# PEER block: the shared expert list over 44 columns of picks instead of 32, made earlier

### What is the reference?

```python
q = (xn @ w_query).reshape(b, s, PEER_HEADS, PEER_QUERY)
s1 = jnp.einsum('bshd,hkd->bshk', q[..., :half], sub_keys1)
s2 = jnp.einsum('bshd,hkd->bshk', q[..., half:], sub_keys2)
v1, i1 = lax.top_k(s1, PEER_TOPK)
v2, i2 = lax.top_k(s2, PEER_TOPK)
cand = (v1[..., :, None] + v2[..., None, :]).reshape(b, s, PEER_HEADS, PEER_TOPK * PEER_TOPK)
sc, ci = lax.top_k(cand, PEER_TOPK)
eidx = i1[ci // 16] * PEER_KEYS + i2[ci % 16]
gate = softmax(sc)
act = jnp.einsum('cd,chkd->chk', xc, expert_u[ec])
y = jnp.einsum('chk,chkd->cd', gate * gelu(act), expert_v[ec])
```

### What does the change do?

The last three pairs (48 columns) go into marks and places, but the first four columns of the second pair are left out of the tally and gathered by every picker from `early_idx`, so that 44 columns are served by the list. Three pairs are routed ahead of the first dot instead of two, the list is made in columns 2 to 7 instead of 9 to 23, and there are ten raw buffers instead of eight. The first list buffer now lies where the marks by token and the spread gates were, so the first list gather waits for the gates' sums. Marks of two pairs are made in bf16 from a table of numbers; the lookup compares eight listed keys instead of reading 128 places.

```diff
-NB = 8
+NB = 10
-PLAIN = 2
+PLAIN = 1
 MERGE = SLOTS - LONE
+MP = RPAIRS - PLAIN
+TOGETHER = 4
+GROUPS = TOK // TOGETHER
+EARLY = 4
-ROUTE_AT = {0: 2, 4: 3}
+ROUTE_AT = {1: 3}
-MARK_AT = {9: 1}
-MARKS = {4: (0, 10), 8: (10, 13), 9: (13, 16)}
-TALLY_AT = {10: 0, 11: 1}
+MARK_AT = {2: 1, 3: 2}
-PLACES_AT = 14
-LOOK_AT = {15: (0, 1, 2), 16: (3, 4, 5), 18: (6, 7)}
-FIND_AT = {17: 0, 19: 1}
-CAPS_AT = 21
-SPLIT_AT = 23
-GATES_FROM = 27
-LIST_AT = (28, 31, 34, 37, 40, 43, 46, 49)
+PLACES_AT = 4
+FIND_AT = 5
+CAPS_AT = 6
+SPLIT_AT = 7
+GATES_BY_TOKEN_AT = 10
+DVE_TOKENS = {12: (24, 36), 14: (36, 48)}
+GATES_FROM, GATES_STEP = 15, 3
+GATES_OUT = 21
+LIST_AT = (22, 26, 30, 34, 38, 41, 44, 47)
-        listed = [at(f"listed{i}", kb, [P, 2, D]) for i, kb in enumerate((64, 90.5, 173, 149))]
+        listed = [at(f"listed{i}", kb, [P, 2, D]) for i, kb in enumerate((117, 90.5, 173, 125))]
...
             def gather_listed(j):
                 if j == 0:
                     pool.wait_ge(s_lists, STEP["list_indices"])
+                    pool.wait_ge(s_gall_p, 1)
...
-                if n == LONE:
+                if EARLY and n == LONE:
+                    pool.wait_ge(s_eidx, PLAIN + 1)
+                if n == LONE + EARLY:
                     pool.wait_ge(s_lists, STEP["own_indices"])
...
                 if n + 1 in LIST_AT:
                     gather_listed(LIST_AT.index(n + 1))
...
+            engine_shares()
             route(0)
             gates(0)
             route(1)
+            route(2)
+            gates(1)
...
             def tally(g):
-                for r in range(g * TOPK, (g + 1) * TOPK):
+                for r in range(max(g * TOPK, EARLY), (g + 1) * TOPK):
...
             for n in range(SLOTS):
                 expert(n)
-                if GATES_FROM <= n < GATES_FROM + BOTH // PAIRG:
-                    add_gates(n - GATES_FROM)
-                if 23 <= n < 28:
-                    matmul(bank[1][:], ones[:], xn2d[:, 0, :], True, True)
+                if GATES_FROM <= n < GATES_FROM + -(-GROUPS // GATES_STEP):
+                    c = n - GATES_FROM
+                    for g in range(c * GATES_STEP, min((c + 1) * GATES_STEP, GROUPS)):
+                        add_gates(g)
```

More of the change, by code:

```diff
@@ L209, in build @@
         iota = keep[:, 2 * P:KEEPW]
-        raw = at("raw", 0, [P, NB, 2, D])
+        raw = [at(f"raw{i}", kb, [P, 2, D]) for i, kb in enumerate((0, 8, 16, 24, 32, 40, 48, 56, 64, 141))]
         key_sb = at("key_sb", 64, [P, 2 * RH, KEYS])
@@ L266, in build @@
-        served, engine, turn_in, dups, cap, cap_off = (counts[:, i:i + 1] for i in range(6))
+        hot_b = at("hot_b", 117, [P, MP, TOPK * KEYS], BF16)
+        hot_a = at("hot_a", 129, [P, MP, TOPK * KEYS], BF16)
+        asc16 = at("asc16", 177, [P, KEYS, TOPK], BF16)
+        parts16 = at("parts16", 85.875, [P, 2, MP - 1, TOPK], BF16)
+        early_idx = at("early_idx", 75.625, [P, TOPK], U32)
+        turned = at("turned", 165, [P, MERGE, P], BF16)
+        hot_t = at("hot_t", 117, [P, GCOLS, KEYS], BF16)
@@ new lines, in build @@
+        gate_t = at("gate_t", 129, [P, 3, GROUPS, MP, TOGETHER, LISTED], BF16)
+        gate_all = at("gate_all", 88, [P, TOK, LISTED])
+        mark16 = at("mark16", 76, [P, P], BF16)
+        gate_rest = at("gate_rest", 76.25, [P, 2, GCOLS])
+        apart = at("apart", 76.625, [P, 3, MP, 2, TOPK])
+        together = at("together", 88, [P, P])
+        turn_of = at("turn_of", 88.5, [P, P])
+        spare = at("spare", 89, [P, P])
+        counts = at("counts", 89.5, [P, 8])
+        served, engine, turn_in, dups, cap, cap_off = (counts[:, i:i + 1] for i in range(6))
@@ L714, in ones_where_zero, with mark_keys @@
                 return a.activation(o, o, ACT.Relu, bias=one[:], scale=-1.0)
[L716 to L722, removed]
+            def mark_keys():
+                act.wait_ge(s_eidx, PLAIN + 1)
+                act.wait_ge(s_lut, 8)
+                act.wait_ge(s_sc, RPAIRS)
+                for i in range(ACT_MARKS):
                     for s, marks in enumerate((hot_a, hot_b)):
-                        marked(marks[:, i, :], parts[:, s, i:i + 1])
-                act.wait_ge(s_apart, 2 * r.stop)
+                        marked(marks[:, 0, i * KEYS:(i + 1) * KEYS], parts[:, s, i:i + 1])
+                act.wait_ge(s_apart, 2 * ACT_MARKS)
                 for marks in (hot_a, hot_b):
-                    last = ones_where_zero(marks[:, r, :])
-                if r.stop == TOPK:
-                    last.then_inc(s_marked0, 1)
+                    last = ones_where_zero(marks[:, 0, :])
+                last.then_inc(s_marked0, 1)
             def mark_tokens(c):
@@ L772, in _ @@
                 a.activation(wd[:, n % NWD, :], fold[:, 0:TOK], ACT.Copy, scale=wg[:, col]).then_inc(s_wd, 1)
-                if n in MARKS:
-                    mark_keys(slice(*MARKS[n]))
                 if n == EXP_AT:
                     picks_exp((2, 3))
-                if TOKENS_FROM <= n < TOKENS_FROM + BOTH // TOKEN_STEP:
+                for q in range(*TURN_AT.get(n, (0, 0))):
+                    turned_keys(q)
+                if TOKENS_FROM <= n < TOKENS_FROM + ACT_TOKENS // TOKEN_STEP:
                     mark_tokens(n - TOKENS_FROM)
-                if n - 1 in TURN_AT:
-                    for q in TURN_AT[n - 1]:
-                        turned_keys(q)
                 if n - 1 in LIST_AT:
@@ L1055, in route @@
                     link(last)
-                    v.scalar_tensor_tensor(number[:, r], parts[:, 0, r], float(KEYS), parts[:, 1, r], ALU.mult, ALU.add
-                                           ).then_inc(s_eidx, 1)
+                    if p > PLAIN:
+                        v.tensor_copy(parts16[:, :, p - PLAIN - 1, :], parts[:, :, r])
+                    last = v.scalar_tensor_tensor(number[:, r], parts[:, 0, r], float(KEYS), parts[:, 1, r], ALU.mult, ALU.add)
+                    if EARLY and p == PLAIN:
+                        link(last)
+                        last = v.tensor_copy(early_idx[:], number[:, r])
+                    last.then_inc(s_eidx, 1)
             def gates(p):
@@ L1066, in mark_keys @@
             def mark_keys(g):
-                dve.wait_ge(s_lut, 8)
+                dve.wait_ge(s_lut, 10)
                 dve.wait_ge(s_sc, RPAIRS)
-                r = slice(g * TOPK, (g + 1) * TOPK)
                 for s, marks in enumerate((hot_a, hot_b)):
-                    last = v.tensor_tensor(marks[:, r, :], parts[:, s, r].unsqueeze(2).to_broadcast([P, TOPK, KEYS]),
-                                           asc[:].unsqueeze(1).to_broadcast([P, TOPK, KEYS]), ALU.is_equal)
+                    last = v.tensor_tensor(marks[:, g, :].rearrange("p (n k) -> p n k", k=TOPK),
+                                           parts16[:, s, g - 1, :].unsqueeze(1).to_broadcast([P, KEYS, TOPK]), asc16[:], ALU.is_equal)
@@ L1081, in engine_shares, with set_apart @@
                     link(last)
                 link(v.tensor_scalar(together[:], together[:], engine, -1.0 / ENGINES, ALU.is_equal, ALU.add))
-            def list_places():
-                dve.wait_ge(s_tally, 2)
-                link(v.scalar_tensor_tensor(rank_key[:], bank[7][:, 0:KEYS], float(COUNTED), desc[:], ALU.mult, ALU.add))
-                link(v.max(top8[:], rank_key[:]))
-                link(v.tensor_scalar(place_of[:, 0, :], rank_key[:], top8[:, 0:1], None, ALU.is_lt))
-                for i in range(1, 8):
-                    to = place_of[:, i % 2, :] if i < 7 else place16[:]
-                    last = v.scalar_tensor_tensor(to, rank_key[:], top8[:, i:i + 1],
-                                                  place_of[:, 1 - i % 2, :], ALU.is_lt, ALU.add)
-                    if i < 7:
-                        link(last)
-                last.then_inc(s_lists, 1)
-                link(v.tensor_copy(top_at[:], top8[:]))
+            def set_apart(i, values):
+                for e in range(2):
+                    last = v.tensor_copy(apart[tiles[e], i, :, e, :], values[tiles[e]])
+                return last
@@ L1101, in list_places, with find @@
                 link(v.tensor_reduce(dups, is_dup[:], AX_X, ALU.add))
-            def count_served():
-                link(v.tensor_scalar(in_list[:], found[:], LISTED - 0.5, None, ALU.is_lt))
+            def find():
+                for b in range(2):
+                    dve.wait_ge(s_look, b + 1)
+                    r = slice(b * MERGE // 2, (b + 1) * MERGE // 2)
+                    shape = [P, MERGE // 2, LISTED]
+                    last = v.tensor_tensor(same[:, r, :],
+                                           bank[4 + b][:, 0:LISTED * MERGE // 2].rearrange("p (r j) -> p r j", j=LISTED),
+                                           parts[:, 1, r].unsqueeze(2).to_broadcast(shape), ALU.is_equal)
+                link(last)
+                link(v.tensor_tensor(same[:], same[:], jota[:].unsqueeze(1).to_broadcast([P, MERGE, LISTED]), ALU.mult))
```

(149 more changed lines are left out.)

192 lines of the change are left out of this document (93 added, 99 removed).

### Where does the old version spend its time?

The page is one execution under the profiler, slowest core; times in us unless marked ns, Lnnn a source line. Parts: engine busy times, 40 slices in busy tenths (PEclk is TensorE's granted clock), DMA queues, the critical chain, the costliest instruction groups (busy, mean ns, idle before and its releaser), DMA issues.

```text
span 376.8 us, 4366 instructions; the slowest of 8 cores (374.3 to 376.9 us)
## 1 busy us (share of the span) xinstructions
PE 262.9 (70%) x1447; PEld 128.0 (34%) x1447; DVE 246.9 (66%) x505; ACT 142.6 (38%) x397; POOL 109.8 (29%) x110
## 2 busy tenths in 40 slices
PE   1629789999740974786243476737969896989983
PEld 1619785435310321453100123212225433445310
DVE  2979638878395212189699987795797652464673
ACT  2251212113300022141318985458714333355454
POOL 5034020000000000006314185322555165364670
PEclk9999699889995789699658589675689999899999
DMA  8999999999999999999999999999999999999982
GB/s 236 321 336 340 297 375 330 339 336 342 337 344 341 343 337 331 342 342 339 326 341 339 348 320 313 349 341 342 339 333 343 334 315 329 343 340 336 335 271 64
DMA packets 19291, 122.50 MB, mean 325 GB/s; under 512 B 3861, under 2 KB 4133, under 8 KB 5061
## 3 DMA queue, kind: packets, MB, share of 16 engines
q0 software_dynamic: 10800, 62.78, 49.5%
q1 hardware_dynamic: 8290, 59.30, 46.6%
q10 hardware_dynamic: 180, 0.16, 0.1%
HBM read 134.69 MB, written 0.26 MB: 358 GB/s over the span
## 4 chain that ended last, share of the span: by engine, by line
DMA 32%; DVE 26%; PE 26%; ACT 8%; issue 6%; POOL 2%; DVEq 0%; POOLq 0%
PE bank L1235 24%; DMA raw<-in_expert_uv,eidx 19%; DMA ring<-in_wstream 12%; DVE mod L825 7%; DVE prod L1188 6%; POOL raw L544 2%; DMA mod<-in_b_ada 2%; DVE found L1135 1%; DVE hot_b L1125 1%; PE bank L1575 1%; DVE xw L875 1%; ACT hot_a L710 1%; ACT hot_b L710 1%; ACT wg L768 1%; ACT wd L772 1%
## 5 line engine op out<-in xcount | busy, mean ns | idle before, releaser
L1235 PE MATMUL bank<-raw,wd 128*64 128x512 f32 x256 | 80.8, 723 | 50.7 <-ACT wd L772 49.5
L1188 DVE SCALAR_TENSOR_TENSOR prod<-raw,xn2d 128x1024 f32<-128x1024 f32 x64 | 78.5, 1226 | 42.7 <-DMA raw<-in_expert_uv,eidx 39.0
L541 POOL DMA_INDIRECT raw<-in_expert_uv,eidx x32 | 36.3, 1134 | 166.3 <-DVE eidx L1049 117.1
L825 DVE SCALAR_TENSOR_TENSOR mod<-ring,csm,mod 128x512 f32<-128x512 f32 (+1 forms) x64 | 66.0, 1031 | 7.7 <-DMA mod<-in_b_ada 3.6
L1235 PEld LDWEIGHTS bank<-raw,wd 128*64 128x64 f32 x256 | 15.5, 155 | 90.6 <-ACT wd L772 76.9
L544 POOL DMA_INDIRECT raw<-in_expert_uv,eidx x29 | 35.5, 1225 | 24.2 <-PE bank L1235 17.8
L761 ACT ACTIVATE gel<-actv 128x1 f32<-128x1 f32 x64 | 12.8, 200 | 70.6 <-DVE prod L1188 69.8
L1235 PE MATMUL bank<-ring,xw 128*64 128x512 f32 (+1 forms) x80 | 24.6, 672 | 1.0 <-DMA ring<-in_wstream 1.0
L772 ACT ACTIVATE wd<-keep,wg 128x64 f32<-128x64 f32 x64 | 22.3, 348 | 2.1
L1235 PEld LDWEIGHTS bank<-xn2T,uT 128*128 128x128 f32 x128 | 15.5, 191 | 11.9 <-issue 11.1
L1285 PE MATMUL bank<-latw,xa 128*128 128x160 f32 x64 | 14.8, 405 | 5.7 <-ACT xa L599 5.7
(11 more groups left out here) (283 smaller groups left out, 423.8 us busy)
## 6 DMA issues: line engine op xcount, KB each, us to landing
ring<-in_wstream SPq DMA_DIRECT2D x50, 1024.0 KB, 19.9
latw<-in_lat_w SPq DMA_DIRECT2D x2, 832.0 KB, 25.5
tab<-in_tab SPq DMA_DIRECT2D x1, 1571.5 KB, 37.4
xa<-in_xa_rest SPq DMA_DIRECT2D x1, 1536.0 KB, 19.7
key_sb<-in_keys SPq DMA_DIRECT2D x1, 1024.0 KB, 25.5
raw<-in_expert_uv,eidx POOLq DMA_INDIRECT x61
xa<-in_xa_first SPq DMA_DIRECT2D x1, 512.0 KB, 7.2
wkT<-in_k_upT SPq DMA_DIRECT2D x1, 256.0 KB, 35.9
```

Source lines behind the costliest of these rows:

```text
L541: nc.gpsimd.indirect_dma_start(target, None, expert_uv, index).then_inc(s_got[n % NB], 16)
L825: last = v.scalar_tensor_tensor(m, rows_in, csm[:, 2, k:k + 1], m, ALU.mult, ALU.add)
L1188: v.scalar_tensor_tensor(prod[:], raw[:, n % NB, 0, :], 1.0, xn2d[:].rearrange("p e n -> p (e n)"), ALU.mult, ALU.mult, accum_out=actv[:, ...
L1235: return nc.tensor.matmul(o, l, r, start=bool(first), stop=bool(last))
```

### How fast was the old version?

| | before |
|---|---|
| median of 3 runs | 382.33 us (381.12 to 383.7) |
| profiled execution: its time, its span | 378.7 us, 376.8 us |
| TensorE busy | 262.9 us (70%) |
| VectorE busy | 246.9 us (66%) |
| ScalarE busy | 142.6 us (38%) |
| GpSimd busy | 109.8 us (29%) |
| moved by DMA | 122.50 MB, mean 325 GB/s |
| HBM read | 134.69 MB |

### What was predicted before the run?

The prediction took the kernel to be bound by DMA transfer where the change acts: 382.3 us plus 15 of idle DMA less 10 from saved bytes gave 387 us, range 376 to 397.

### Did it help?

Change in run time: +7.0%.

The changed kernel takes 408.96 us (median of 4 runs, 408.05 to 419.01) against 381.73 us before: a ratio of 1.0704, 95% interval 1.0641 to 1.0766. It is 27 us slower, where 5 were forecast. The highest run, 419.01 us, had one half of the chip disturbed and is left out of the ratio. The profiled execution has a span of 406.0 us, against 376.8.

What follows compares the result with a forecast made beforehand.

Steps and rivals of the forecast that it cites:

- The stage is bound by transfer.: From first gather to last, DMA share 0.96 to 1.00 at about 340 GB/s, while TensorE and VectorE still have idle time.
- The first list gather waits for the gates and holds the own gathers behind it, some 15 us.: In GpSimd's order behind gather 21: gates expected at 262 to 270 us, columns 22 on held, DMA idle some 15 us.
- Gathers 0 to 21 have landed near 250 us, moving without a break from 181 us.: Gathers ahead of the first list gather: about 22.5 MB, 66 us from about 181 us, so landed near 250 us.
- 3.0 to 3.9 MB fewer bytes, 9 to 11 us.: Gather queue: shared picks grow about with the square of columns, 1.9 times for 44, less overflow; 9 to 11 us saved.
- The sum, +15 - 10 = +5 us.: Whole kernel: 382.3 us plus 15 of idle DMA less 10 from saved bytes gives 387 us.
- The strongest way to the other side, cheaper marks and lookup.: Cheaper lookup and bf16 marks bring gates by 254 us, idle only 4 us, total 376 us; chance faster by over 1% 0.27.

### Why the prediction had the direction right and the size wrong

The main cause of the slowdown of 27 us is 32.7 us in which the DMA, the bound of this stage, had too few gathers outstanding. It lies in two stretches, and the longer list gave back only 6.5 us. Taking the second stretch away and nearly half of the first (the steps of the list spread over more columns, and a place of its own for the first list buffer, so that its gather does not wait for the gates, at the price of one raw buffer) gave 382.1 us with the same 44 listed columns, where the kernel before took 380.3.

- *The stage is bound by transfer.* Right. Outside the two stretches the changed kernel's DMA was busy 0.99 of the time or more, and over five variants the kernel before's time, less the saved bytes, plus the idle DMA came within 5 us of the measured time.
- *The first list gather waits for the gates and holds the own gathers behind it, some 15 us.* Right in kind and nearly in size: GpSimd waited 21.13 us and the DMA lost 17.7. The gates came at 275 us, not at 262 to 270, as the columns ahead of them were late, but the gathers ran out later too, near 257 and not 250 us. With the list gathers put behind the gates the loss there fell to 4.4 us and the kernel took 393.8 us.
- *Gathers 0 to 21 have landed near 250 us, moving without a break from 181 us.* This is the step that failed. The prediction listed VectorE's work up to column 20 and used it only to date the gates. It never asked whether columns 3 to 8 free their buffers as fast as the DMA fills them. They did not: tallies, turned keys and lookup stood in successive columns, so that gathers 13 and 14 went out at 219 and 228 us where one is due every 3 us. That cost 15.0 us. Spreading the steps, with the same work, cut it to 6.6 us and the kernel from 409 to 399 us, 8 us by the ratios. Without this stretch the other two terms, +17.7 - 6.5, give about 393 us (an estimate), within the range. (ScalarE also made no weight before 198 us, as it was busy with marks; gather 10 went out at 201.95 us here and at 201.66 us with the steps spread, so what that is worth was not tried.)
- *3.0 to 3.9 MB fewer bytes, 9 to 11 us.* Over-sized: 2.21 MB, 6.5 us. The list saved 4.3 MB of 67.1 with 32 columns and 6.5 MB with 44. That is 1.5 times the bytes for 1.375 times the columns, where a square gives 1.9. Whether the eight places of a key or the missing first four columns cut it was not tried.
- *The sum, +15 - 10 = +5 us.* Measured in the same terms it is +15.0 + 17.7 - 6.5 = +26 us.
- *The strongest way to the other side, cheaper marks and lookup.* Marks did fall to 1.22 us from 2.29. But their layout made TensorE read every sixteenth number, and a tally of 16 products took 4.03 us where it takes 1.89 with the marks stored whole, at the same granted clock of 0.5. Stored whole, the marks took VectorE 2.29 us again, and the kernel still took 402.9 us, about 4 us less by its ratio, which is hardly clear of the noise. And the gates came at 275 us, not by 254.

TensorE's granted clock was 0.54 between 210 and 257 us, against 0.74 between 210 and 260 us before; it had done nothing for 16.7 us before 196.6 us. A column's four products took 1.98 us at a granted clock of 0.5 and 1.08 us at full clock. How much of the first stretch is the half clock was not tried apart.

Nor was the rest of the first stretch, 6.6 us with the steps spread and 8.5 us with nine buffers besides. With the steps spread and the list gathers late, GpSimd clears `gate_t` for 3.95 us from 224.80 us, right ahead of gather 15, which then goes out at 228.92 us without a wait. Column 5, whose buffer it takes, had been added up at 224.1 us. So this gather went out nearly 4 us late for work in its own engine's order, in a window (220 to 230 us) in which the DMA was busy 0.60 of the time. What moving the clearing would give back was not tried. The products of columns 4 and 5 in that run:

```profile
221.28 2.82 PE L1269 MATMUL bank<-raw,wd 128*64 128x512 f32 x8
```

### What carries over to other kernels?

Where one engine issues all transfers in one order, a wait put on one of them is a wait on all behind it: compare the point at which it is released with the columns that the buffers ahead can cover. Moving such a wait behind its release can meet the next one, as when the list gathers stood behind the gates, with the steps spread: the reuse of two list buffers held GpSimd for 18.67 and 13.31 us, and the DMA lost 10.4 us. And when side work is pulled ahead, check column by column that buffers come free at the pace of the DMA; several round trips between engines in successive columns stop it though every engine has idle time.

### What did the runs show of the hardware?

A stride of 32 bytes in both operands doubled the time of these products. The 16 products of a tally, 128x128 bf16, took 4.03 us with both marks read at a stride of 32 bytes, and 1.89 us with them contiguous, in the kernel that stored the marks key after key, both at a granted clock of 0.5. The Trainium skill, Advanced Engine Details and Errata, SBUF Cachelines, says that accesses which each fall in a different 16-byte line are slower; the trace agrees, with 4.03 us against 1.89.

For VectorE the layout works the other way: comparing 2048 bf16 numbers took 1.22 us with the picks running innermost and 2.29 us where one pick is repeated along the innermost run.

GpSimd's clearing of `gate_t` stops some of VectorE's small instructions. In the run with the steps spread and the list gathers late, GpSimd's lines and VectorE's:

```profile
224.80 3.95 POOL L567 MEMSET gate_t<- 128x4608 bf16 x1
228.92 0.94 POOL L558 DMA_INDIRECT raw<-in_expert_uv,eidx  x1 [0.16 <-issue]
```

```profile
224.31 4.47 DVE L1081 TENSOR_SCALAR gate<-gexp,gsum 128x16 f32<-128x16 f32 x1
...
229.04 0.23 DVE L1081 TENSOR_SCALAR gate<-gexp,gsum 128x16 f32<-128x16 f32 x1
```

The scaling of 16 numbers takes 0.23 us when GpSimd is quiet and 4.47 us here, ending when the clearing does. The Trainium skill, Advanced Engine Details and Errata, VectorE Performance Modes, has Vector instructions that use the second SBUF port and GpSimd instructions block each other; the trace agrees, in the 4.2 us by which the scaling was held up. That the scaling used this port is inferred from the hold-up. In the changed kernel itself the clearing (229.35 to 233.30 us) let a comparison of 384 bf16 numbers and its sum pass at 0.56 and 0.55 us and stretched only the next instruction, a TENSOR_SCALAR, to 1.55 us.
